# A streaming-encoder layer on 8 cores: k and v projected ahead of q, token factors spread by row copies

## What was changed

The kernel loads 68 near tokens, then the k/v weights, the 124 far tokens, q in two pieces of 1 MB, and then the memory tokens. The key tiles become 68 and 124 tokens. TensorE multiplies k/v for the near and the far tile first, then the first piece of q, turns the memory tokens, multiplies the second piece of q, and turns q behind the memory keys. `root_rows` is written by nine copies of rows, on GpSimd for the first norm and on DVE for the second, and `turn_roots` is gone. The parts of the last up chunk are split one pair of chunks sooner. The memory attention's product moves behind the first piece of the second pair of gates.

```diff
-TILES = ((0, P), (P, TK))
+FAR = TK - TC
+TILES = ((0, TC), (TC, TK))
...
-Q_PIECES = 4
+Q_PIECES = 2
...
+ROOT_RUNS = [(0, 0, 0, T), (1, 0, QUAD, QUAD), (1, QUAD, 2 * QUAD, QUAD), (1, 2 * QUAD, 3 * QUAD, T - 2 * QUAD),
+             (2, 0, 2 * QUAD, 2 * QUAD), (2, 2 * QUAD, 0, T - 2 * QUAD),
+             (3, 0, 3 * QUAD, QUAD), (3, QUAD, 0, QUAD), (3, 2 * QUAD, QUAD, T - 2 * QUAD)]
...
-ROOT = {name: i + 1 for i, name in enumerate(("x", "q", "mem", "k", "mk", "mq", "x2"))}
+ROOT = {name: i + 1 for i, name in enumerate(("x", "k", "mem", "q", "mk", "mq", "x2"))}
...
                     load((*key, "piece", k), src[k])
-            sp.dma_start(x_t[:, :], x_in[0:P, :]).then_inc(x_loaded, 16)
-            for k in range(Q_PIECES):
-                at_k = k * KD // Q_PIECES
-                load(("q", "piece", k), w_q[at_k // KP][:, at_k % KP * COLS:(at_k % KP + KD // Q_PIECES) * COLS])
-                if k == 0:
-                    sp.dma_start(x_far, x_in[P:TK, :]).then_inc(x_far_loaded, 16)
+            sp.dma_start(x_t[0:TC, :], x_in[0:TC, :]).then_inc(x_loaded, 16)
+            load_all(("kv",), w_kv, 1)
+            sp.dma_start(x_far, x_in[TC:TK, :]).then_inc(x_far_loaded, 16)
+            load_all(("q",), w_q)
             sp.dma_start(mem_t, mem_in).then_inc(mem_loaded, 16)
-            load_all(("kv",), w_kv, 1)
             load_all(("mk",), w_mk)
...
                     signal(key, last)
-            def turn_roots(n, roots):
-                ps = bank_for(("roots", n))
-                for c in range(QB):
-                    last = nc.tensor.matmul(ps[:, c:c + 1], turned_ident[0:T, P - c * QUAD:2 * P - c * QUAD], roots, start=True, stop=True)
-                signal(("roots", n), last)
-
             def project_memory(name, part, ps):
...
             for n in range(2):
-                turn_input(n, x_t[:, n * COLS:(n + 1) * COLS])
-            wait_taken(pe, ("gain", 0))
-            project_whole(("q",), own_f, parts=range(Q_PIECES // 2), of=Q_PIECES)
+                turn_input(n, x_t[0:TC, n * COLS:(n + 1) * COLS])
+            w = whole_piece(("kv", "piece", 0))
+            kv_bank = bank_for(("kv",))
+
+            def project_kv(t, k):
+                a, b = TILES[t]
+                return nc.tensor.matmul(kv_bank[0:b - a, t * 2 * KV:(t + 1) * 2 * KV], h_f[:, k, a:b],
+                                        w[:, k * 2 * KV:(k + 1) * 2 * KV], start=(k == 0), stop=(k == KD - 1))
+
+            for k in range(KD):
+                if k % QB == 0:
+                    wait_taken(pe, ("gain", X_INPUTS[k // QB]))
+                project_kv(0, k)
             pe.wait_ge(rel_loaded, 16)
...
             pe.wait_ge(x_far_loaded, 16)
-            turn_input(2, x_far)
-            wait_taken(pe, ("gain", 1))
-            project_whole(("q",), own_f, parts=range(Q_PIECES // 2, Q_PIECES), of=Q_PIECES)
+            for n in range(2):
+                turn_input(X_INPUTS[2 + n], x_far[:, n * COLS:(n + 1) * COLS])
+            for k in range(KD):
+                if k % QB == 0:
+                    wait_taken(pe, ("gain", X_INPUTS[2 + k // QB]))
+                last = project_kv(1, k)
+            signal(("kv", "piece", 0), last)
+            project_whole(("q",), own_f, parts=(0,))
             pe.wait_ge(mem_loaded, 16)
             for n in range(4):
-                turn_input(3 + n, mem_t[:, n // 2, n % 2 * COLS:(n % 2 + 1) * COLS])
-            wait_taken(pe, ("gain", 2))
-            ps = bank_for(("kv",))
-            w = whole_piece(("kv", "piece", 0))
-            for t, (a, b) in enumerate(TILES):
-                for k in range(KD):
-                    last = nc.tensor.matmul(ps[0:b - a, t * 2 * KV:(t + 1) * 2 * KV], h_f[:, k, a:b],
-                                            w[:, k * 2 * KV:(k + 1) * 2 * KV], start=(k == 0), stop=(k == KD - 1))
-            signal(("kv", "piece", 0), last)
-            turn(("q",))
+                turn_input(MEM_INPUTS[n], mem_t[:, n // 2, n % 2 * COLS:(n % 2 + 1) * COLS])
+            project_whole(("q",), own_f, parts=(1,))
             pe.wait_ge(gain_split, 4)
...
                 project_memory("mk", part, ps)
+            turn(("q",))
             pe.wait_ge(k_normed, 1)
...
             turn(("mq",))
-            turn_roots(0, one_stat("x", 0, T))
             project(("conv", 0), *with_halo, parts=(1,))
...
             own_f = h_f[:, :, 0:T]
-            project_pair("gates", 0, (own_f, own_f), (0,))
+            project_pair("gates", 0, (own_f, own_f), (0, 1))
             turn(("conv", 2))
-            project_pair("gates", 0, (own_f, own_f), (1,))
             pe.wait_ge(mprobs_ready, 1)
...
             project_pair("gates", 0, (own_f, own_f), (2, 3))
-            for t in range(2):
-                wait_taken(pe, ("mprobT", t))
-                wait_taken(pe, ("mv", t))
...
-            signal(("mattn",), last)
+
+            def attend_memory():
+                for t in range(2):
+                    wait_taken(pe, ("mprobT", t))
+                    wait_taken(pe, ("mv", t))
...
+                signal(("mattn",), last)
+
             for n in (1, 2):
                 project_pair("gates", n, (own_f, own_f), (0,))
+                if n == 1:
+                    attend_memory()
                 turn_pair("gates", n - 1)
...
             project_pair("ups", 0, (m_f, m_f), (1,))
-            project_pair("ups", 0, (m_f, m_f), (2,))
-            pe.wait_ge(scale_ready, 1)
-            turn_roots(1, stats("up_scale", T))
-            project_pair("ups", 0, (m_f, m_f), (3,))
+            project_pair("ups", 0, (m_f, m_f), (2, 3))
             for n in range(1, LAST_UP // 2):
...
             act_.wait_ge(x_loaded, 16)
-            square(x_t[:, :], junk, one_stat("x", 0))
-            wait_taken(act_, ("gain", 0))
-            wait_taken(act_, ("gain", 1))
-            nc.scalar.activation(h_hi[:, :, 0:TC], h_f[:, :, 0:TC], ACT.Copy).then_inc(own_hi_ready, 1)
+            square(x_t[0:TC, :], junk[0:TC, :], one_stat("x", 0, TC))
             act_.wait_ge(x_far_loaded, 16)
             act_.wait_ge(squares, 1)
-            square(x_far, junk[0:OWN, :], one_stat("x", 1, OWN))
+            square(x_far, junk[0:FAR, :], one_stat("x", 1, FAR))
             wait_taken(act_, ("relvec",))
...
             act_.wait_ge(root_ready, ROOT["x"])
-            take_raw(("q",), x_root)
-
-
-            for n in MEM_INPUTS:
-                take_gained_hi(n)
-            split_to("mk", "piece", 0)
+            act_.wait_ge(padded, 2)
+            act_.wait_ge(pe_done, DONE[("kv",)])
+            for t, (a, b) in enumerate(TILES):
+                ins = nc.scalar.activation(kv_tok[0:b - a, t, :], bank[BANK[("kv",)]][0:b - a, t * 2 * KV:(t + 1) * 2 * KV],
+                                           ACT.Copy, scale=one_stat("x", t, b - a))
+            ins.then_inc(taken[BANK[("kv",)]], 1)
+            nc.scalar.activation(h_hi[:, :, 0:TC], h_f[:, :, 0:TC], ACT.Copy).then_inc(own_hi_ready, 1)
+            act_.wait_ge(mem_loaded, 16)
             for t in range(2):
...
                 square(mem_t[:, t, :], junk, one_stat("mem", t))
+            for n in MEM_INPUTS:
+                take_gained_hi(n)
+            split_to("mk", "piece", 1)
+            take_raw(("q",), x_root)
             act_.wait_ge(relvec_out, 16)
...
                 .then_inc(relflip_in, 16)
-            split_to("mk", "piece", 1)
-            act_.wait_ge(pe_done, DONE[("kv",)])
-            nc.scalar.activation(kv_tok[:, 0, :], bank[BANK[("kv",)]][:, 0:2 * KV], ACT.Copy, scale=one_stat("x", 0))
-            take(("kv",), kv_tok[0:OWN, 1, :], bank[BANK[("kv",)]][0:OWN, 2 * KV:4 * KV], one_stat("x", 1, OWN))
             split_to("mv", "piece", 1)
...
             for i in range(0, LAST_UP - 2, 2):
+                if i == LAST_UP - 4:
+                    split_to("up", LAST_UP, "piece", 1)
                 last_tap(i)
...
                 silu(i + 1)
-            split_to("up", LAST_UP, "piece", 1)
             last_tap(LAST_UP - 2)
...
                 pool.wait_ge(ident_turned, n + 1)
-            nc.gpsimd.memset(kv_tok[OWN:P, 1, KV:2 * KV], 0.0).then_inc(padded, 1)
-            pool.wait_ge(padded, 1)
+            for t, at in enumerate((OWN, 3 * QUAD)):
+                nc.gpsimd.memset(kv_tok[at:P, t, KV:2 * KV], 0.0).then_inc(padded, 1)
+                pool.wait_ge(padded, t + 1)
+            nc.gpsimd.memset(root_rows[:, :], 0.0).then_inc(rows_cleared, 1)
             root("x")
+            root("k")
+            pool.wait_ge(rows_cleared, 1)
+            pool.wait_ge(root_ready, ROOT["x"])
+            for n, (side, at, to, count) in enumerate(ROOT_RUNS):
+                nc.gpsimd.tensor_copy(root_rows[to:to + count, side:side + 1], one_stat("x", 0)[at:at + count, :]).then_inc(x_spread, 1)
+                pool.wait_ge(x_spread, n + 1)
+            root("mem")
             root("q")
-            root("mem")
-            root("k")
             root("mk")
             root("mq")
```

(121 more changed lines are left out.)

## The computation

```python
h = rms_norm(x, norm_mix)
b_c, c_c, x_c, q, k, v, mq, g = split(h @ w_in)
y_conv = (b_c * causal_dwconv(c_c * x_c, conv_w)) @ w_br_conv            # 3 taps
q, k = rms_norm(q, q_norm), rms_norm(k, k_norm)                          # 8 q heads, 2 k/v heads of 64
y_attn = sliding_window_attention(q, k, v, rel_bias, sinks) @ w_br_attn  # window 128, chunks of 64
mk, mv = split(rms_norm(mem, norm_mem) @ w_mem_kv)                       # 256 memory tokens
y_mem = memory_attention(rms_norm(mq), rms_norm(mk), mv) @ w_br_mem      # 4 heads of 128
gates = sigmoid(g + b_gate)
x = x + (gates[0] * y_conv + gates[1] * y_attn + gates[2] * y_mem) @ w_o
gt, val = split(causal_dwconv(rms_norm(x, norm_ffn) @ w_up, ffn_conv_w) + ffn_conv_b)
x = x + (silu(gt) * val) @ w_down                                        # 1024 -> 5632 -> 1024, all float32
```

## Baseline

| what | before |
| --- | --- |
| time, median of 3 (lowest to highest) | 244.5 us (244.1 to 244.92) |
| profiled execution: its own time, and its span | 244.67 us, 242.9 us |
| spans of the 8 cores | 240.6 to 242.9 us |
| TensorE matmul busy | 229.0 us, 94% |
| DVE, ACT, GpSimd busy | 110.8, 93.5, 17.7 us |
| TensorE waits: for tables, for q's weights, for the last up chunk's low part | 7.3, 1.6, 0.9 us |
| weights and inputs moved | 76.66 MB, mean 316 GB/s |

### Its profile

How to read it: one execution, slowest core, us unless ns; L and a number is a source line. 1 busy time by engine, 2 the same in 40 slices (tenths; PEclk the granted TensorE clock), 3 DMA queues, 4 the chain that set the end, 5 groups by cost and what they waited for, 6 DMA issues and landing times.

```text
span 242.9 us, 5623 instructions; the slowest of 8 cores (240.6 to 242.9 us)
## 1 busy us (share of the span) xinstructions
PE 229.0 (94%) x2476; PEld 133.2 (55%) x2476; DVE 110.8 (46%) x181; ACT 93.5 (38%) x198; POOL 17.7 (7%) x27
## 2 busy tenths in 40 slices
PE   0599999999999999999999999999999999899993
PEld 0325778776766556655555566565555555453330
DVE  6304979986699301002024866223443434674001
ACT  2212874939995400502027741103141404644000
POOL 0101151002020200000000000000101010001000
PEclk9999999999999999999999999999999999999999
DMA  6999999999999999999999999999999999999911
GB/s 153 245 362 329 327 331 333 362 320 336 348 339 331 351 333 321 331 328 309 328 333 339 344 344 345 337 349 348 337 340 343 336 332 333 313 352 332 343 66 43
DMA packets 11282, 76.66 MB, mean 316 GB/s; under 512 B 1294, under 2 KB 1528, under 8 KB 2426
## 3 DMA queue, kind: packets, MB, share of 16 engines
q1 hardware_dynamic: 10816, 75.37, 91.8%
q10 hardware_dynamic: 442, 0.94, 1.8%
HBM read 76.04 MB, written 0.27 MB: 314 GB/s over the span
## 4 chain that ended last, share of the span: by engine, by line
PE 86%; DVE 6%; DMA 4%; ACT 1%; issue 1%; SPq 0%; ACTq 0%
PE bank L536 38%; PE bank L492 9%; PE bank L494 8%; PE bank L493 8%; PE bank L763 8%; PE bank L567 4%; PE bank L505 4%; DMA stage<-w_q_dram 4%; PE bank L547 2%; DVE stage_lo L1019 2%; DVE mem_lo L1043 1%; DVE attention L1036 1%; PE bank L702 1%; ACT w_hi L786 1%; PE bank L574 1%; PE bank L664 1%
## 5 line engine op out<-in xcount | busy, mean ns | idle before, releaser
L536 PE MATMUL bank<-stage,h_f 128*32 128x256 f32 (+1 forms) x1536 | 85.6, 380 | 0.0
L536 PEld LDWEIGHTS bank<-stage,h_f 128*32 128x32 f32 (+1 forms) x1536 | 45.4, 101 | 35.7 <-issue 1.8
L1019 DVE TENSOR_TENSOR stage_lo<-stage,w_hi 128x2048 fp32r<-128x2048 f32 x18 | 41.0, 2287 | 14.5 <-ACT w_hi L786 14.4
L786 ACT ACTIVATE w_hi<-stage 128x2048 fp32r<-128x2048 f32 x18 | 33.9, 1908 | 4.8 <-DMA stage<-w_mq_dram 3.2
L1081 DVE TENSOR_TENSOR tok<-bank,root_rows 128x512 f32<-128x512 f32 x16 | 10.3, 685 | 40.5 <-PE bank L536 40.5
L937 ACT ACTIVATE up_t<-bank,params 128x64 f32<-128x64 f32 x44 | 13.7, 414 | 39.2 <-PE bank L567 37.7
L492 PE MATMUL bank<-w_hi,h_hi 128*66 128x512 f32 (+1 forms) x56 | 22.7, 405 | 0.9 <-DVE stage_lo L1019 0.9
L494 PE MATMUL bank<-w_hi,h_lo 128*66 128x512 f32 (+1 forms) x56 | 22.0, 394 | 0.0
L493 PE MATMUL bank<-stage_lo,h_hi 128*66 128x512 f32 (+1 forms) x56 | 22.0, 393 | 0.0
L763 PE MATMUL bank<-stage,act 128*64 128x512 f32 x88 | 19.3, 593 | 0.0
L973 POOL TENSOR_TENSOR stat<-stat,neg_half 128x2 f32<-128x2 f32 (+3 forms) x7 | 9.2, 1316 | 129.5 <-DVE stat L1048 129.5
(11 more groups left out here) (130 smaller groups left out, 232.9 us busy)
## 6 DMA issues: line engine op xcount, KB each, us to landing
stage<-w_up_dram SPq DMA_DIRECT2D x22, 1024.0 KB, 9.5
stage<-w_gate_dram SPq DMA_DIRECT2D x12, 1024.0 KB, 11.7
stage<-w_down_dram SPq DMA_DIRECT2D x11, 1024.0 KB, 13.0
stage<-w_conv_dram SPq DMA_DIRECT2D x6, 1024.0 KB, 27.7
stage<-w_branch_dram SPq DMA_DIRECT2D x6, 1024.0 KB, 7.6
stage<-w_o_dram SPq DMA_DIRECT2D x4, 1024.0 KB, 8.7
stage<-w_q_dram SPq DMA_DIRECT2D x4, 512.0 KB, 11.2
stage<-w_mk_dram SPq DMA_DIRECT2D x2, 1024.0 KB, 20.6
```

The costliest lines, as they stand in the source:

```text
L536: last = nc.tensor.matmul(ps[chunk][quadrant * QUAD:quadrant * QUAD + tokens.stop - tokens.start, half], xs[chunk][:, kk, tokens], w[:, at ...
L786: nc.scalar.activation(w_hi[:, s % SPLIT_SLOTS, 0:WIDTH[PIECES[n]]], staged(n), ACT.Copy).then_inc(hi_ready, 1)
L1019: nc.vector.tensor_tensor(stage_lo[:, n % STAGE_SLOTS, part], staged(n), w_hi[:, s % SPLIT_SLOTS, part].bitcast(f32), ALU.subtract).then_i ...
```

## On the chip

Run time went up by 4.2%.

The changed kernel is slower by 4.2%: 254.9 us (median of 9, 254.13 to 255.87) against 244.75 us (median of 10, 243.76 to 245.37). The ratio is 1.0419, with a 95% interval of 1.0398 to 1.044.

The account below looks back on a forecast made before the run. TensorE was taken as the bound: memory products 4.0 us later plus q's transposes (0.5) make 4.5, less 2.7 saved gives +1.8, taken as +1.4 for an earlier k/v landing: 245.9 us, range 243.6 to 248.3.

Parts of the forecast that it names:

- That the far tokens would be there when wanted: At the start, far tokens' transposes: 1.3 us including a wait for their gain, with no wait for their transfer counted.
- That the projection of k and v for the near tokens would start at 11.3: First products on TensorE: near k/v starts at 11.3 against 10.88 before, and takes 6.8 us at half pace.
- the 0.4 us taken off the sum for an earlier landing of its weights: k/v weights at the start: allowing for an earlier landing, the sum of +1.8 us was taken as +1.4.
- That the chain from turning the memory rows to the first split weights takes 8.7 us, with 5.3 us of TensorE work behind it: Before the memory products: half of q and the transposes cover 5.3 of some 8.7 us, leaving 3 us of new idle time.
- the foreseen 26.9: Time in us at which the memory rows are turned on TensorE, said to be about 5 us later than before.
- the 35.4 of the prediction: Time in us at which the memory products begin, said to be 4.0 later than the 31.4 before.
- Pace behind a wait: TensorE losing pace in the new idle time before the memory products: would add about 2 us, not in the sum.
- That no other wait would arise: TensorE's new idle time was put at 3 us, before the memory products; no wait was counted before the memory keys' transposes.
- That 2.7 us would leave TensorE's path: Two root products leave TensorE, about 0.9 us each, and splitting the last up parts sooner ends a 0.9 wait: 2.7.

## Afterwards

### Why the prediction was wrong

The forecast was 245.9 us (243.6 to 248.3), slower by 1.4 us; measured were 254.9, slower by 10.2. The direction was right and the size was not.

**The main cause** is that the far tokens' transfer has 124 rows. It took 20.8 us from issue to landing; with four rows of padding and nothing else altered it took 10.6, and the kernel 249.4 us instead of 254.9 (5.3 us by the ratios). Of the rest, 5.5 us go when the memory tokens are loaded and turned ahead of q, with both transfers padded and ACT and DVE taking the memory features first. With 0.5 us for padding the near transfer too, which is inside the noise, those account for the whole loss and 1.1 us more.

**That the far tokens would be there when wanted: this step failed.** The prediction allowed 1.3 us for transposing the far tokens, with a wait for DVE's gain on them, and none for their transfer; it looked at bytes and order alone. TensorE waited 4.12 us for the transfer. Two runs rule out its place in the queue as the cause. With the far tokens issued ahead of the k/v weights the kernel took 259.2 us, because the weights then landed at 20.0. And the kernel before, its far transfer raised from 64 to 68 rows, was slower by 1.7% (interval 1.3 to 2.1%). The Trainium skill, "DMA: Bandwidth & Descriptors", in its section on why a DMA increments its semaphore by 16, says that a transfer runs on the largest number of engines up to 16 that divides the outermost size of both its source and its destination, which is the row count here. By that rule it is 16 engines for 64, 80 and 128 rows, and 4 for 68 and 124. The runs agree: landing took 10.6 us for 64 and for 128 rows and 20.8 for 124. The trace does not name the engine of a packet, but at most 4 of the 124 packets were in flight for 93% of the time and never more than 5, against up to 14 of the 128.

**That the projection of k and v for the near tokens would start at 11.3**: measured 11.45, with 6.3 us at half pace against 6.8 foreseen. Right. But the 0.4 us taken off the sum for an earlier landing of its weights had no row behind it and did not come: they landed at 11.4.

**That the chain from turning the memory rows to the first split weights takes 8.7 us, with 5.3 us of TensorE work behind it**: right. From 32.60 to 41.38 are 8.8 us, of which 3.44 were waiting, against 3 foreseen. (From the foreseen 26.9, the 8.7 lead to 35.6, and not to the 35.4 of the prediction.) This is the part of the loss that was seen beforehand.

**Pace behind a wait: named, priced at 2 us, and left out of the sum.** On the slowest core it came twice. After 4.12 us of waiting the granted clock stood at 0.50, and the transposes and the k/v products of the far tokens took 1.91 and 5.08 us instead of the 1.07 and 3.72 of the kernel with 128 far rows. From the start of the one to the end of the other that is 1.8 us more (6.78 against 4.96), since the faster pace brought a wait of 0.34. After the 3.44 us wait it came again. From the first memory product to k's transposes it took 14.3 us (41.38 to 55.69) against 11.3 before (31.41 to 42.69); q's transposes, which now stand in that stretch, are some 0.3 of the 3.0, so the pace cost about 2.7. The wait alone does not decide it. All eight cores of the changed kernel had this wait of 3.44 us; core 6 kept its clock at 1.00 behind it, took 11.5 us for the same stretch, and was the fastest of the eight (248.3 us against 253.9 for the slowest). With the wait gone, and one of 0.7 us in its place, the clock stayed at 1.00 on every core.

**That no other wait would arise**: one of 1.3 us did, before the memory keys' transposes, behind DVE's scaling of the keys. It stands in all five kernels that have the changed start or a variant of it. What makes it was not tried.

**That 2.7 us would leave TensorE's path: mis-sized as a gain.** In the changed kernel the work did go: TensorE's lag behind the kernel before shrinks from 14.2 us at the memory keys' transposes (61.56 to 75.72) to 10.7 at the downs (221.63 to 232.37). But with row copies in place of the root products and the earlier splits, alone on the kernel before, the ratio was 0.998 (0.9952 to 1.0007), some 0.5 us and not clear of zero. The downs began 2.6 us sooner, and TensorE then waited 2.1 us for their weights on the slowest core, where no core had waited for them before: the stream of weights was nearly as long as TensorE's work. The prediction took TensorE alone as the bound, and the slack of the weights behind it was under the 2.7.

The ledger in ratios, each to the kernel before: 1.0419 as changed; 1.0202 with the far rows padded; 1.0181 with the near rows padded too; 0.9956 with the memory tokens ahead of q.

### What to carry to other kernels

When a tile's edge moves, look at the row count of each transfer, and not only at its bytes. Here 124 rows took twice the landing time of 128, and what stood behind them in the queue paid too; 64, 80 and 128 rows did not show this, so pad or round to a multiple of 16. When work is moved ahead of a chain that other engines must walk, count what is left behind it to cover that chain. If that leaves TensorE a new wait, add a loss of pace as a possible cost: the same 3.44 us wait cost nothing more on some cores and 2.7 us on others, and the slowest core sets the time. A cut on the busiest engine is worth no more than the slack of the transfers that run beside it.

### What the runs showed of the hardware

- With 124 rows instead of 128, a transfer of 4 KB rows took 20.8 us from issue to landing instead of 10.6. At most 4 of its packets were in flight for 93% of the time, against up to 14 of the 128, and each took 326 ns (median) instead of 159. A transfer of 1 MB queued behind 68 and 124 rows landed 18.5 us after its issue.
- Waits of 4.1 and 3.4 us left the slowest core of the changed kernel at a granted clock of 0.50 for some 5 to 6 us of busy work. The same 3.44 us wait did so on seven of its eight cores, and on six of eight with 128 far rows; the others kept 1.00. Behind waits of 0.7 and 0.9 us no core fell.
- At the start, the first products ran at half pace (eight matmul instructions of q in 6.44 us, the next eight in 3.65), in a stretch for which the windows print a granted clock of 1.00. The trace's clock records of that core begin only at 16.6 us, close to where the half pace ends (17.3), and in the kernel before with 68 far rows at 25.4, inside the eight instructions that took 5.17. So a 1.00 printed ahead of the first record says nothing of the slow start; the length of like instructions does.
